# Routing stage of a hybrid encoder block: the gate exponential is issued one turn later, and GpSimd's product waits for one marking only

## The diff under test

On GpSimd, the wait for the second marking (`marked[1]`) ahead of both halves is taken out; each half still waits for its own marking. On ScalarE, `gates_of(n)` leaves its place between `scale_features(n + 2)` and `keep_queries(n + 2, 0)` and becomes `gates_of(n - 1)` at the head of the next turn of the loop, with the last one behind the loop.

```diff
                 pool.memset(eps[:], EPS).then_inc(eps_done, 1)
                 for n in range(TB):
 
-                    pool.wait_ge(marked[1], n + 1)
                     for j, rows in ((0, slice(0, 8)), (1, slice(8, 16))):
                         pool.wait_ge(marked[j], n + 1)
                         h4 = hit[j].rearrange("p (h s) r -> p h s r", h=PHEADS)
...
                 for n in range(TB):
+                    if n:
+                        gates_of(n - 1)
                     if n + 2 < TB:
                         root(n + 2)
                         scale_rows(n + 2)
                         scale_features(n + 2)
-                    gates_of(n)
-                    if n + 2 < TB:
                         keep_queries(n + 2, 0)
                     if n:
                         keep_turned(n - 1)
                     if n + 2 < TB:
                         keep_queries(n + 2, 1)
+                gates_of(TB - 1)
                 keep_turned(TB - 1)
```

## The computation

```python
q = (xb @ w_q).reshape(tb, PEER_HEADS, 2, PEER_D_KEY // 2)
s = jnp.einsum("thmd,mkd->thmk", q, sub_keys).astype(jnp.float32)
s_top, i_top = lax.top_k(s, K)                      # K = 16 of 128 keys
cand = (s_top[:, :, 0, :, None] + s_top[:, :, 1, None, :]).reshape(tb, PEER_HEADS, K * K)
cand_idx = (i_top[:, :, 0, :, None] * PEER_N_KEYS + i_top[:, :, 1, None, :]).reshape(tb, PEER_HEADS, K * K)
best, pos = lax.top_k(cand, K)
expert = jnp.take_along_axis(cand_idx, pos, axis=-1)
gate = jax.nn.softmax(best, axis=-1)
```

## The kernel as it stood

| what | value |
|---|---|
| median of 3 runs | 5105.22 us (5102.14 to 5105.48) |
| time of the profiled execution | 5102.14 us |
| its span | 5100.5 us |
| PE busy | 4503.8 us (88%) |
| VectorE (DVE) busy | 3584.1 us (70%) |
| ScalarE (ACT) busy | 1533.9 us (30%) |
| GpSimd (POOL) busy | 2199.5 us (43%) |
| first and last marking of `hit` begins at | 2246.9 and 2589.1 us |

### Its profile

The page is one execution under the profiler, slowest core; times in us unless marked ns, Lnnn a source line. Parts: engine busy times, 40 slices in busy tenths (PEclk is TensorE's granted clock), DMA queues, the critical chain, the costliest instruction groups (busy, mean ns, idle before and its releaser), DMA issues. The chain is left out here.

```text
span 5100.5 us, 68987 instructions
## 1 busy us (share of the span) xinstructions
PE 4503.8 (88%) x23172; PEld 3705.3 (73%) x23172; DVE 3584.1 (70%) x7429; ACT 1533.9 (30%) x2729; POOL 2199.5 (43%) x1840
## 2 busy tenths in 40 slices
PE   7999999355599979988739599999999999999999
PEld 6888888344344448766538488998998899988888
DVE  3000000687567842269979599999999999999999
ACT  3111100355467742112139422222222222222221
POOL 4222210355334411115467355555555555555554
PEclk9999999676799989999869799999999999999999
DMA  4222221100321134311018899999999899999998
GB/s 137 84 83 83 83 67 39 58 22 30 113 87 50 59 110 153 101 38 42 26 49 231 264 347 333 338 340 334 335 337 339 322 335 337 339 336 332 328 338 295
DMA packets 376377, 978.51 MB, mean 192 GB/s; under 512 B 31096, under 2 KB 155800, under 8 KB 375960
## 3 DMA queue, kind: packets, MB, share of 16 engines
q0 software_dynamic: 156416, 575.12, 30.9%
q1 hardware_dynamic: 218688, 397.83, 23.1%
q10 hardware_dynamic: 1152, 4.19, 0.2%
HBM read 858.96 MB, written 116.75 MB: 191 GB/s over the span
## 5 line engine op out<-in xcount | busy, mean ns | idle before, releaser
L2368 PE MATMUL e_ph<-e_x,e_u 128*128 128x384 f32 x6144 | 1202.5, 337 | 63.5 <-DVE e_x L2433 52.4
L2368 PEld LDWEIGHTS e_ph<-e_x,e_u 128*128 128x128 f32 x6144 | 1096.7, 189 | 137.4 <-issue 47.9
L2390 PE MATMUL e_po<-e_v,e_w 128*128 128x512 f32 x3840 | 996.4, 395 | 22.4 <-DVE e_v L2466 12.5
L2348 POOL DMA_INDIRECT e_row<-in_v_exp,expert_tok x512 | 610.4, 1192 | 478.8 <-DVE e_tok L2493 425.4
L2390 PEld LDWEIGHTS e_po<-e_v,e_w 128*128 128x128 f32 x3840 | 710.8, 188 | 141.9 <-issue 15.2
L2348 POOL DMA_INDIRECT e_row<-in_u_rows,expert_tok x512 | 592.1, 1156 | 477.7 <-DVE e_row L2482 431.3
L324 PE MATMUL proj_acc<-xn,w_tile 128*128 128x512 f32 (+1 forms) x3456 | 677.5, 358 | 4.9 <-POOL w_tile L354 4.9
L2493 DVE SCALAR_TENSOR_TENSOR e_tok<-e_row,e_slot,e_tok 128x1024 f32<-128x1024 f32 x512 | 653.6, 1282 | 9.1 <-DMA e_tok<-h_tok_dram 9.1
L324 PEld LDWEIGHTS proj_acc<-xn,w_tile 128*128 128x128 f32 x3456 | 574.8, 188 | 107.4 <-POOL w_tile L354 5.1
L2482 DVE SCALAR_TENSOR_TENSOR e_row<-e_row,e_tok 128x1024 f32<-128x1024 f32 x512 | 620.8, 1217 | 7.0 <-DMA e_row<-in_u_rows,expert_tok 6.9
L284 DVE COPY proj_out<-proj_acc 128x1280 f32<-128x1280 f32 x25 | 37.3, 1492 | 659.1 <-PE proj_acc L324 646.5
(11 more groups left out here) (314 smaller groups left out, 6723.3 us busy)
## 6 DMA issues: line engine op xcount, KB each, us to landing
e_u_raw<-in_u_exp SPq DMA_DIRECT2D x128, 512.0 KB, 6.6
e_v_raw<-in_v_exp SPq DMA_DIRECT2D x128, 512.0 KB
gates_dram<-g_out SPq DMA_DIRECT2D x6, 8192.0 KB, 30.3
e_g<-gates_dram SPq DMA_DIRECT2D x128, 384.0 KB, 6.6
feat_dram<-proj_out POOLq DMA_DIRECT2D x50, 640.0 KB, 5.8
w_raw<-in_w_feat SPq DMA_DIRECT2D x50, 512.0 KB, 4.9
raw<-feat_dram SPq DMA_DIRECT2D x22, 640.0 KB, 6.2
mx_gate<-feat_dram SPq DMA_DIRECT2D x16, 640.0 KB, 4.0
```

The costliest lines, as they stand in the source:

```text
L2348: pool.indirect_dma_start(out=row[r % RB][:], out_offset=None, in_=u_rows if r < TOK_ROWS else v_rows, in_offset=bass.IndirectOffsetOnAxis ...
L2368: ins = nc.tensor.matmul(ph[q % 2][:, 0:tn], u[b][j][:, kk, :], xs[m][:, kk, t0:t0 + tn], start=(i == 0), stop=(i == 3 * DC - 1))
L2390: ins = nc.tensor.matmul(out, w[b][j][:, blk * P:(blk + 1) * P], v[2 * odd + b][m][:, half * HALF:(half + 1) * HALF], start=(n == 0 and (f ...
```

## Measured

The kernel now needs 1.8% more time.

| | before | after |
|---|---|---|
| median | 5103.77 us (5102.14 to 5105.48, 4 runs) | 5195.77 us (5190.1 to 5203.18, 4 runs) |
| span of the profiled execution | 5100.5 us | 5195.0 us |
| VectorE busy in that span | 3584.1 us | 3660.1 us |

The kernel after takes 1.0181 times as long (95% interval 1.0164 to 1.0199), 92 us more. Two kinds of start cut the routing stage in the traces: the scores of each block on PE, and the store of the routed rows that ends the stage. The scores of the second block are the first inside the loop that the change touches. From them to the store it took 382.8 us before (2228.87 to 2611.68) and 472.5 us after (2230.14 to 2702.59), 89.6 us more, where the two spans differ by 94.5 us.

What follows compares the result with a forecast made beforehand. VectorE was taken to bound the routing stage; about +80 us from the exponential's later place and about +16 us from GpSimd's earlier start led to a forecast of 5200 us, range 5172 to 5226 us.

Steps and rivals of the forecast that it cites:

- the first part: ScalarE in routing: moving block n's exponential behind both query copies of block n+2 costs about +80 us.
- the second: GpSimd in routing: starting its product while VectorE still marks costs about +16 us, showing in blocks 7 and 8.
- The loop: Routing: scores, second query copy, table load, exponential, gate sum, next scores close in 50.2 us, about 12 us over VectorE's need.
- 37.3 us a block: Routing before the change: VectorE, busy 325.23 of 336.00 us over about nine blocks, sets the time of a block.
- The price of switching tables: ScalarE, between second query copy and exponential: the table load takes 1.28 us.
- the loop ends after seven blocks: Routing: delay holds for n = 0 to 6; for n = 7 PE has no row sum, later blocks no queries.
- The hold by GpSimd: VectorE's small products ahead of the second marking are held by GpSimd's product, an estimated 5 to 8 us a block.
- the hold hides behind the exponential: In the seven delayed blocks, VectorE's 5 to 8 us hold by GpSimd disappears in the wait for the exponential.
- The other side: Routing: exponential comes in time, engines do not hold each other; only last block's earlier start counts, about 5101 us; faster 0.02.

## Looking back

### Why the prediction was right

**The main cause** is the order on ScalarE. The exponential of a block stands behind both query copies of the block two further on, and these wait for PE, which cannot start before VectorE has read the scores. VectorE in turn wants the exponential before it reads the next scores. That closes a loop through PE, ScalarE and VectorE. A turn of it took 49.2 us where one had taken 38.4 us before, of which VectorE was busy for 36.8 us; over seven turns that made 75.5 of the 89.6 us that routing lost. With this part alone the kernel took 5183.75 us, 73 us over the kernel before, and its routing stage was 81.4 us longer. The second cost is VectorE being held by GpSimd; it shows only in the last blocks, where the loop is gone, with 14.1 us. The forecast had +80 us for the first part, +16 us for the second and 5200 us in all; measured were 5195.77 us.

**The loop was forecast at 50.2 us a block**, by adding up its steps from one turn of the trace before. It came out at 49.2 us, and with the exponential behind only one query copy at 41.2 us against 42.1 us worked out the same way. The rows of before were enough for it because each of its steps has a duration of its own there, whatever ended the wait before. The forecast of +80 us for this part was 5 us too high; with the exponential's move alone the same seven turns lost 79.0 us. The sum came this near in part by rounding: 50.2 less the 37.3 us a block that it started from is 12.9 us, or 90 us over seven, and it was taken as about 12 and then as 80. The excess was 10.8 us, because the loop is 1.0 us shorter and because these seven turns had taken 38.4 us each before, 1.1 us over those 37.3 us. In one turn after, the scores and the row sum on PE took 3.40 and 13.90 us, where the turn behind the forecast had 3.79 and 14.57 us: together 1.1 us less. Nor was VectorE the only bound before: in the seven turns it waited 6.2 us for ScalarE's square root.

**The price of switching tables** was taken from the row, 1.28 us. In the trace after, the load started 0.01 us after the copy ended (2463.02 + 0.60 against 2463.63) and the exponential started 1.30 us after the load had started. The Trainium skill, page "ScalarE: Activation LUTs", section "What ACT_TABLE_LOAD costs", states about 1283 ns for the load, with which the trace agrees, and about 2.66 us with a drain; this chain shows 1.30 us from the load's start to the exponential's, and the measurement decides.

**That the loop ends after seven blocks** was right in the trace after: the eighth gate sum shows no wait for ScalarE. With the exponential's move alone it still waited, by 1.04 us, and that turn took 2.4 us more than before, so the seventh block was not a sharp end: PE without its row sum was not quite quick enough, and with both parts the hold by GpSimd covered that remainder.

**The hold by GpSimd was forecast at 5 to 8 us a block.** It measured 7.7 us (4.82, 2.31, 1.29 and 2.65 us, in place of 0.49, 0.29, 0.29 and 2.29 us). In the seven turns of the run with GpSimd's earlier start alone 7.0 us of it showed, as waits of VectorE for ScalarE went away. That the hold lasts until GpSimd's instruction ends is shown by halving that instruction: it fell by 2.16 us and the held pair by 2.15 us. The Trainium skill, page "SBUF — State Buffer", section "Who interferes with whom", states that a VectorE instruction with two SBUF inputs contends with a GpSimd instruction that reads SBUF; the section "SBUF: two separate sides" of the same page adds that whichever starts first keeps the shared ports for the whole instruction and the other is blocked. The rows agree: the products with both inputs in SBUF were held, while VectorE's sum over the residual rows, with one input in PSUM, took its usual 1.21 us beside GpSimd's folds.

**That the hold hides behind the exponential** was right, and it is why the kernel lost 92 us and not 131 us: the two parts alone cost 73 and 58 us. With both, VectorE reaches the gate sum some 8 us later and so waits 4.2 us there instead of 12.6 us, and the exponential hardly moves for it: it starts 37.4 us after the scores with both parts and 38.0 us after them with its own move alone. In the last blocks the forecast had +16 us and the traces show +14.1 us: two holds of 7.8 us, less 1.5 us in the last block, which from its first marking to the store took 24.7 us in place of 26.2 us.

**The other side**, no loss and some 3 us won at the end, failed in both of its conditions: the exponential came too late in seven turns, and GpSimd's earlier start cost 58 us when it was the only change. The gain in the last block was there, with 1.5 us.

### What to carry to other kernels

When an instruction moves behind another on an in-order engine, write down what that other waits for and follow it back to the consumer of the moved one: if the path returns to it, add up the durations round that loop and compare with the present time of a turn. A wait in a trace with two faults is not the price of the fault that ends it: here 29.6 us of waiting stood for a part that costs 73 us alone, as the other fault had eaten the slack. Before letting GpSimd start earlier, look at what VectorE does at that moment: here small products with both inputs in SBUF paid the full length of the GpSimd instruction (4.82 us in place of 0.49 us).

### What the runs showed of the hardware that was not expected

The hold goes both ways, which no step of the forecast had. A GpSimd fold of 128x128 elements that takes 0.40 us alone took 2.33 us (2455.78 to 2458.11) beside VectorE's second marking, which ended at 2457.85:

```profile
2455.78 2.33 POOL L1691 TENSOR_TENSOR r_pick<-r_hit 128x128 f32<-128x128 f32 x1
```

A longer idle stretch of PE did not make its restart dearer. After 13.4 us of idle the granted clock was 0.50 from 2470 to 2478 us, the lower of its two levels, and 1.00 from 2480 us on, 3.6 us after the scores had begun; the row sum that followed took 13.90 us. In the kernel before, after only 3.25 us of idle, it was 0.50 from 2420 to 2426 us, 0.86 in the next 2 us, and the row sum took 14.57 us. Why the clock came back later after the shorter idle time is left open. Two lines from before, then three from after:

```profile
2424.00:2426.00 2.00, 2.00 (x9) 1.31 (x8) 2.00 (x17) 0.55 (x3) 0.75 (x2) 0.50 0.46 186
2426.00:2428.00 2.00, 2.00 (x5) 0.90 (x4) 2.00 (x17) 0.59 (x3) 0.00 (x0) 0.86 0.00 0
...
2476.00:2478.00 2.00, 1.61 (x14) 1.64 (x16) 1.93 (x13) 1.15 (x1) 0.00 (x0) 0.50 0.02 4
2478.00:2480.00 2.00, 2.00 (x25) 1.88 (x22) 1.96 (x13) 0.00 (x0) 0.00 (x0) 0.69 0.52 158
2480.00:2482.00 2.00, 2.00 (x9) 1.04 (x8) 2.00 (x17) 1.14 (x4) 0.00 (x0) 1.00 0.26 104
```
